# Feed-forward tiles and RMS steps with one SBUF operand, a fourth lane, and second turns ahead of the last begun chunk

### Which function is being tuned?

```python
def swiglu(h, w_in, w_out):
    gu = h @ w_in
    return (jax.nn.silu(gu[..., :D_FF]) * gu[..., D_FF:]) @ w_out
...
def first_block(x, ...):
    h = x
    for i in range(DEPTH):                       # layer 0: MLA mixer, layer 1: dilated mixer
        g = norm_g[i]
        hn = rms_norm(h, g[0])
        y = mixer(hn)
        h = h + rms_norm(y, g[1])
        h = h + rms_norm(swiglu(rms_norm(h, g[2]), ffn_w_in[i], ffn_w_out[i]), g[3])
        h = h + (p[i] @ ple_w_proj[i]) * jax.nn.sigmoid(h @ ple_w_gate[i])
    return h
...
def conv_ffn(h, w_up, ffn_conv_w, w_down):
    u = h @ w_up
    a, b = u[..., :D_FF_2], u[..., D_FF_2:]
    a = causal_dwconv(a, ffn_conv_w)             # three taps along the sequence
    return (jax.nn.gelu(a) * b) @ w_down
...
def second_block(x, ...):
    for l in range(DEPTH):                       # layers 2 and 3 of the kernel
        mix = hybrid_mixer(x, ...)               # retention, block attention, short convolution
        x = layer_norm(DN_ALPHA * x + mix, ln1_g[l], ln1_b[l])
        f = conv_ffn(x, w_up[l], ffn_conv_w[l], w_down[l])
        x = layer_norm(DN_ALPHA * x + f, ln2_g[l], ln2_b[l])
    return x

def reference(...):
    x = first_block(...)
    return second_block(x, ...)
```

### What was edited?

In the feed-forward tiles the up half is scaled and gated in place in its PSUM bank, and the high and low halves of the hidden tile are made from there, where before an SBUF tile (`conv`) held the product; there are four lanes of PSUM banks and SBUF tiles, not three. In the RMS step (`add_rms_y`) the gain is multiplied into the rows in PSUM, each half after its squares are summed and the second half among the Newton steps, and the last step reads the rows from PSUM, not from `t1`. The Newton steps on single columns become `tensor_scalar` with the other operands as scalars. Where a stage begins with token block 0 alone, the turn of block 1 now stands ahead of the last begun chunk; the gate stage begins three chunks that way, not two, and so do the mixers of layers 2 and 3. The turn of block 0 for the first two feed-forwards moves into the middle of the last block of the product with the output weights. The rows of the first tiles are waited for bank by bank. Left out of the diff below are a view of `lanes`, the semaphore that falls away, the same edit of the second `wo3`, a renamed counter, and ScalarE's copies of the mixers' banks, now one for each token block since a block's banks lie together.

```diff
@@ -27,7 +27,7 @@
 GROUP = 6
 LEAD = 3
 HOLD = 3
-LANES = 3
+LANES = 4
 
 MLA_Q, MLA_KV, NOPE, ROPE, MLA_V = 384, 256, 64, 32, 64
 MLA_A = MLA_Q + MLA_KV + ROPE
@@ -94,15 +94,14 @@
            T_FFN2: (4, 5, 2, 3), T_FFN3: (4, 5, 2, 3),
            T_RET2: (6, 7), T_RET3: (6, 7)}
 Y_AT = {("wo", 0): (3, 5), ("wo", 1): (0, 3), ("out", 0): (0, 6)}
-FFN_AT = (3, 5, 4, 4)
-ROWS_AT = {T_FFN0: ((3, 4), (7, 0)), T_DIL: ((4, 5), (6, 7)), T_FFN1: ((0, 1), (3, 4)),
+FFN_AT = (2, 4, 4, 4)
+ROWS_AT = {T_FFN0: ((3, 4), (7, 0)), T_DIL: ((4, 5), (6, 7)), T_FFN1: ((0, 1), (3, 5)),
            T_FFN2: ((0, 1, 6), (7, 0, 1)), T_FFN3: ((0, 1, 6), (7, 0, 1))}
 ROWS_BEFORE = {t: TB * sum(len(ROWS_AT[u][0]) for u in ROWS_AT if u < t) for t in ROWS_AT}
 R_AT = {T_FFN0: 7, T_DIL: 7, T_FFN1: 0}
 BIAS_AT = (0, 1, 2, 7)
 GAINED = (T_MLA, T_MLA_C, T_FFN0, T_DIL, T_FFN1)
 
-RMS_YS = (("wo", 0), ("out", 0), ("wo", 1), ("out", 1))
 YS = (("wo", 0), ("out", 0), ("proj", 0), ("wo", 1), ("out", 1), ("proj", 1), ("wo", 2), ("out", 2), ("wo", 3), ("out", 3))
 
 
...
@@ -453,11 +451,13 @@
 
             def begin(t, cs, cols, part):
 
+                last = len(cs) - 1
                 views = []
                 for k, c in enumerate(cs):
+                    if k == last:
+                        turn_block(t, 1)
                     views.append(chunk(c, cols))
                     part(k, *views[k], 0)
-                turn_block(t, 1)
                 for k, view in enumerate(views):
                     part(k, *view, 1).then_inc(chunk_used, 1)
 
@@ -465,23 +465,24 @@
 
 
                 held = len(ROWS_AT[t][0])
-                made = [0]
 
                 def part(k, hi, lo, tb):
                     tok = slice(tb * P, (tb + 1) * P)
-                    if tb == 1:
-                        pe.wait_ge(rows_copied, ROWS_BEFORE[t] + held)
+                    firsts, bank = ROWS_AT[t][0], ROWS_AT[t][tb][k]
+                    if tb == 1 and bank in firsts:
+                        pe.wait_ge(rows_copied, ROWS_BEFORE[t] + firsts.index(bank) + 1)
                     for kt in range(KT):
                         arrive(t, tb, kt)
-                        ins = split_x(psum[:, ROWS_AT[t][tb][k], 0:2 * P], xt_hi[:, kt, tok], xt_lo[:, kt, tok],
+                        ins = split_x(psum[:, bank, 0:2 * P], xt_hi[:, kt, tok], xt_lo[:, kt, tok],
                                       hi[:, kt, :], lo[:, kt, :], kt == 0, kt == KT - 1)
                     ins.then_inc(rows_made, 1)
 
                 views = []
                 for k in range(held):
+                    if k == held - 1:
+                        turn_block(t, 1)
                     views.append(chunk(c + k, 2 * P))
                     part(k, *views[k], 0)
-                turn_block(t, 1)
                 for k in range(held):
                     part(k, *views[k], 1)
                 for k in range(held):
@@ -604,16 +605,13 @@
                     arrive(t, tb, 4)
                     return wide_block(tb, m, hi, lo, PROJ_N, xt, gate_at)
 
-                begin(t, (C_GATE[l], C_GATE[l] + 1), D, gate_part)
-                gates = [chunk(C_GATE[l] + m, D) for m in (2, 3)]
-                for m in (2, 3):
-                    ins = wide_block(0, m, *gates[m - 2], PROJ_N, xt, gate_at)
-                ins.then_inc(gate0_ready, 1)
+                begin(t, range(C_GATE[l], C_GATE[l] + 3), D, gate_part)
+                gate3 = chunk(C_GATE[l] + 3, D)
+                wide_block(0, 3, *gate3, PROJ_N, xt, gate_at).then_inc(gate0_ready, 1)
                 pe.wait_ge(p_ready, l + 1)
                 proj = chunk(C_PROJ[l], D)
                 wide_block(0, 0, *proj, 1, ot, proj_at).then_inc(y0_ready, 1)
-                for m in (2, 3):
-                    wide_block(1, m, *gates[m - 2], PROJ_N, xt, gate_at).then_inc(chunk_used, 1)
+                wide_block(1, 3, *gate3, PROJ_N, xt, gate_at).then_inc(chunk_used, 1)
                 turn_block(then, 0)
                 wide_block(1, 0, *proj, 1, ot, proj_at).then_inc(chunk_used, 1)
 
@@ -736,8 +734,7 @@
             wo3 = wo_part(0, 3)
             wo3(0).then_inc(y0_ready, 1)
             wo2(1).then_inc(chunk_used, 1)
-            wo3(1).then_inc(chunk_used, 1)
-            turn_block(T_FFN0, 0)
+            wo3(1, lambda: turn_block(T_FFN0, 0)).then_inc(chunk_used, 1)
             ffn(0)
             ple(0, T_PLE0, T_DIL)
 
...
@@ -851,27 +847,31 @@
                 n = l - 2
                 c = C_MIX[l]
                 t = (T_MIX2, T_MIX3)[n]
-                def mix_part(half, hi, lo, tb):
+                def mix_bank(b, tb):
+                    return psum[:, b % 2 + 2 * tb, :]
+
+                def mix_part(k, hi, lo, tb):
+                    b, half = divmod(k, 2)
                     arrive(t, tb, 4 * half)
                     tok = slice(tb * P, (tb + 1) * P)
                     for j in range(4):
                         kt = 4 * half + j
-                        ins = split_x(psum[:, tb, :], xt_hi[:, kt, tok], xt_lo[:, kt, tok], hi[:, j, :], lo[:, j, :],
+                        ins = split_x(mix_bank(b, tb), xt_hi[:, kt, tok], xt_lo[:, kt, tok], hi[:, j, :], lo[:, j, :],
                                       kt == 0, kt == KT - 1)
                     return ins
 
-                begin(t, (c, c + 1), BANK, mix_part)
-                for b in range(1, 3):
-                    if b == 2:
+                begin(t, range(c, c + 3), BANK, mix_part)
+                for k in range(3, 6):
+                    b, half = divmod(k, 2)
+                    if k == 4:
                         pe.wait_ge(ret_copied, 3 * n + 1)
-                    for half in range(2):
-                        rows_product(c + 2 * b + half, BANK, range(4 * half, 4 * half + 4), xt,
-                                     [psum[:, 2 * (b % 2) + tb, :] for tb in range(TB)], half == 0, half == 1)
+                    rows_product(c + k, BANK, range(4 * half, 4 * half + 4), xt,
+                                 [mix_bank(b, tb) for tb in range(TB)], half == 0, half == 1)
                 for b in range(3):
                     tiles_product(c + 6 + b, 4 + b)
                 pe.wait_ge(ret_copied, 3 * n + 2)
                 for b, kts in enumerate((range(0, 3), range(3, 6), range(6, 8))):
-                    rows_product(c + 9 + b, RW, kts, xt, [psum[:, 2, 0:RW], psum[:, 3, 0:RW]], b == 0, b == 2)
+                    rows_product(c + 9 + b, RW, kts, xt, [psum[:, 1, 0:RW], psum[:, 3, 0:RW]], b == 0, b == 2)
 
                 pe.wait_ge(ret_roped, n + 1)
                 pe.wait_ge(ret_copied, 3 * n + 3)
...
@@ -999,9 +999,8 @@
                 else:
                     act.wait_ge(chunk_used, y_chunk(*y) + 1)
                 rows = y_rows(y, tb)
-                squares(tb, rows[:, 0:BANK], 2 * tb).then_inc(squared, 1)
-                act.wait_ge(y_gained, TB * RMS_YS.index(y) + tb + 1)
-                squares(tb, rows[:, BANK:], 2 * tb + 1, at=BANK).then_inc(squared, 1)
+                for half in range(2):
+                    squares(tb, rows[:, half * BANK:(half + 1) * BANK], 2 * tb + half, at=half * BANK).then_inc(squared, 1)
 
             def border(t, y, c, normed):
 
@@ -1011,18 +1010,20 @@
                         y_squares(y, tb)
                     if tb == 1:
                         ahead(c, LEAD)
-                        copy_rows(t, 0)
+                        copy_rows(t, 0, False)
                     turn_hi_block(t, xt_hi, tb)
                     if normed:
                         act.wait_ge(rows_ready, rows_of(t) + tb + 1)
                         h_squares(tb)
-                copy_rows(t, 1)
-
-            def copy_rows(t, tb):
+                copy_rows(t, 0, True)
+                copy_rows(t, 1, False)
+                copy_rows(t, 1, True)
+
+            def copy_rows(t, tb, last):
 
                 if t in ROWS_AT:
                     held = len(ROWS_AT[t][0])
-                    for k in range(held):
+                    for k in (held - 1,) if last else range(held - 1):
                         act.wait_ge(rows_made, ROWS_BEFORE[t] + tb * held + k + 1)
                         nc.scalar.activation(first_rows[:, k, tb, :], psum[:, ROWS_AT[t][tb][k], 0:2 * P],
                                              ACT.Copy).then_inc(rows_copied, 1)
...
@@ -1383,13 +1387,16 @@
                 for n in range(3):
                     for a, y, half, w in rounds:
                         if y.shape[-1] == 1:
-                            ins = v.scalar_tensor_tensor(w, y, y, half, ALU.mult, ALU.mult)
+                            ins = v.tensor_scalar(w, y, y, half, ALU.mult, ALU.mult)
                         else:
                             step(v.tensor_tensor(w, y, y, ALU.mult))
                             ins = v.tensor_tensor(w, w, half, ALU.mult)
                     step(ins)
                     for a, y, half, w in rounds:
-                        ins = v.scalar_tensor_tensor(y, w, 1.5, y, ALU.add, ALU.mult)
```

(63 more changed lines are left out.)

### What did one profiled run look like?

One profiled execution on the slowest core, in us unless ns is written; L12 is line 12 of the kernel. 1 busy time (PEld: TensorE's weight loads), 2 busy tenths in 40 slices (PEclk: granted clock), 3 DMA queues, 4 the chain that ended last, 5 costly groups with the idle time before them and its releaser, 6 DMA issues.

```text
span 1684.5 us, 24378 instructions
## 1 busy us (share of the span) xinstructions
PE 1524.0 (90%) x10238; PEld 1391.2 (83%) x10238; DVE 917.4 (54%) x1270; ACT 675.6 (40%) x829; POOL 1060.4 (63%) x255
## 2 busy tenths in 40 slices
PE   6897999989999999879999899779899997978897
PEld 5787999878999999779988789678888797878885
DVE  5456888233222322468871354568880448488843
ACT  5664333334443444543343445233334254233330
POOL 4264777954765556547778676446669575366684
PEclk8998999999999999989999899889999998989999
DMA  5364444544654555334555455234445553244451
GB/s 199 127 253 147 148 168 163 188 150 151 192 178 154 161 188 180 112 124 167 173 175 177 148 206 175 100 109 167 159 166 200 206 187 101 100 175 151 153 202 70
DMA packets 63382, 271.71 MB, mean 161 GB/s; under 512 B 5979, under 2 KB 28689, under 8 KB 36274
## 3 DMA queue, kind: packets, MB, share of 16 engines
q1 hardware_dynamic: 38300, 242.62, 42.1%
q10 hardware_dynamic: 24981, 27.61, 5.0%
HBM read 269.08 MB, written 8.21 MB: 165 GB/s over the span
## 4 chain that ended last, share of the span: by engine, by line
PE 53%; DVE 31%; issue 7%; ACT 7%; DVEq 1%; POOL 1%; DMA 0%; SPq 0%; ACTq 0%
PE psum L416 50%; DVE ht_hi L1496 9%; DVE lanes L1493 5%; ACT lanes L1039 2%; DVE h L1448 1%; PE psum L561 1%; DVE lanes L1484 1%; DVE lanes L1485 1%; DVE lanes L1483 1%; DVE newton L1386 1%; ACT w_hi L962 1%; DVE lanes L1492 1%; DVE lanes L1495 1%; PE psum L776 1%; DVE lanes L1477 1%
## 5 line engine op out<-in xcount | busy, mean ns | idle before, releaser
L408 POOL TENSOR_TENSOR w_lo<-raw,w_hi 128x2048 fp32r<-128x2048 f32 (+3 forms) x251 | 1060.2, 4249 | 599.6 <-ACT w_hi L962 599.3
L416 PE MATMUL psum<-xt_hi,w_hi 128*128 128x256 f32 x1792 | 518.7, 289 | 71.5 <-DVE ht_lo L1497 70.2
L416 PE MATMUL psum<-xt_lo,w_hi 128*128 128x256 f32 x1792 | 511.8, 286 | 0.0
L416 PE MATMUL psum<-xt_hi,w_lo 128*128 128x256 f32 x1792 | 511.4, 285 | 0.0
L962 ACT ACTIVATE w_hi<-raw 128x2048 fp32r<-128x2048 f32 (+3 forms) x251 | 438.2, 1752 | 162.7 <-DMA raw<-w_tail 94.2
L416 PEld LDWEIGHTS psum<-xt_hi,w_hi 128*128 128x128 f32 x1792 | 348.5, 194 | 85.1 <-DVE ht_lo L1497 77.6
L416 PEld LDWEIGHTS psum<-xt_lo,w_hi 128*128 128x128 f32 x1792 | 348.8, 195 | 0.1
L416 PEld LDWEIGHTS psum<-xt_hi,w_lo 128*128 128x128 f32 x1792 | 348.6, 195 | 0.0
L416 PE MATMUL psum<-w_hi,xt_hi 128*128 128x256 f32 (+3 forms) x600 | 205.5, 352 | 20.5 <-DVE xt_lo L1460 11.8
L416 PE MATMUL psum<-w_lo,xt_hi 128*128 128x256 f32 (+3 forms) x600 | 200.7, 343 | 0.0
L416 PE MATMUL psum<-w_hi,xt_lo 128*128 128x256 f32 (+3 forms) x600 | 200.4, 343 | 0.0
(11 more groups left out here) (203 smaller groups left out, 1491.8 us busy)
## 6 DMA issues: line engine op xcount, KB each, us to landing
raw<-w_tail SPq DMA_DIRECT2D x156, 1024.0 KB, 4.9
raw<-w_dil SPq DMA_DIRECT2D x24, 1024.0 KB, 4.9
raw<-w_mix SPq DMA_DIRECT2D x24, 1024.0 KB, 4.9
raw<-w_dil SPq DMA_DIRECT2D x16, 576.0 KB, 4.3
bias_tiles<-bias_rows ACTq DMA_DIRECT2D x1, 6912.0 KB
gbuf<-gain_rows ACTq DMA_DIRECT2D x12, 512.0 KB, 5.1
dbias<-bias_tiles ACTq DMA_DIRECT2D x16, 384.0 KB, 6.4
raw<-w_mla_a SPq DMA_DIRECT2D x3, 1024.0 KB, 7.7
```

The lines of the kernel that those rows point to most:

```text
L408: nc.gpsimd.tensor_tensor(w_lo[:, s, 0:width], raw[:, s, 0:width], w_hi[:, s, 0:width].bitcast(F32), ALU.subtract).then_inc(lo_split, 1)
L416: return nc.tensor.matmul(dst, lhsT, rhs, start=start, stop=stop)
```

### What were the times without the change?

| what | value |
|---|---|
| time, median of 3 runs | 1683.98 us (1683.36 to 1685.82) |
| the profiled execution, its own time | 1686.32 us |
| its span in the trace | 1684.5 us |
| mean granted TensorE clock | 0.959 of full speed |
| PE (TensorE matmuls) busy | 1524.0 us, 90% of the span |
| DVE (VectorE) busy | 917.4 us, 54% |
| ACT (ScalarE) busy | 675.6 us, 40% |
| POOL (GpSimd) busy | 1060.4 us, 63% |
| HBM read and written over the span | 165 GB/s |

### What was predicted before the run?

The prediction took VectorE, slow through SBUF operands, to bound the kernel where the change acts. 1684 less 68 (loops) less 18 (borders) made 1598 us; with perhaps a little more from the clock it said 1596, range 1576 to 1618.

### Did it help?

Faster: a run takes 5.9% less time than it did.

The changed kernel takes 1584.03 us (median of 4 runs, 1583.41 to 1584.99) against 1683.67 us for the kernel before beside it (1680.68 to 1685.82): a ratio of 0.941, 95% interval 0.9394 to 0.9426. That is 99.6 us less.

What follows compares the result with a forecast made beforehand.

Steps and rivals of the forecast that it cites:

- the SBUF operands: Feed-forward loops: VectorE slow through SBUF operands; SBUF-to-SBUF cast 1952 ns, like-sized subtraction with one PSUM operand 424 ns.
- the clock: TensorE's granted clock, 0.97 in a feed-forward loop: it could give a little more beyond the sum of 1598 us.
- The loops: Four feed-forward loops: VectorE falls below 3 us a tile, TensorE's 5.8 us becomes the limit, 66 to 70 us back.
- The fourth lane as mere slack: Feed-forward loops: a fourth lane adds slack once TensorE's 5.8 us a tile is the limit; no size of its own.
- Outside the loops: Borders between stages: 18 us back in all, for shorter waits, the overlap and single-column chains.
- the second token block's residual step: RMS step at four borders: reading PSUM instead of t1 (1285 against 3380 ns) brings the second block 2 to 4 us earlier.
- single-column chains: At the borders: counted with shorter waits and the overlap in the 18 us back; no size of their own.
- The waits that the new order was to trade: Borders: a begun chunk behind the second turn fills much of 11.8 us for turned tiles, costing some of 11.8 for rows.
- The rival, that writes to SBUF make VectorE slow: Loops stay as they are, early turns idle TensorE some 2.9 us at nine borders: 1710 us; slower given 0.02.

### Why was the prediction right, and which of its terms were mis-sized?

**The main cause.** The feed-forward tiles were bound by VectorE, and VectorE by GpSimd: steps with two SBUF operands, and the cast from SBUF to SBUF, waited until GpSimd's subtraction (4.6 us each) had ended. The changed steps on the up half read at most one operand from SBUF and do not wait (424 to 433 ns in all 88 tiles). The new tile body alone, in the kernel before, took 1610.6 us instead of 1684.5, which is 73.9 of the 99.6 us measured. With GpSimd's work cut to 64 columns of a chunk, the products with the weights' low halves left out and VectorE's old steps kept, the old cast took 294 ns instead of 1952 on average, and the loops ran at TensorE's pace without any change to VectorE. The prediction had the SBUF operands right; that they wait for GpSimd is what the timelines and the runs added.

**The whole sum: near, and in part by luck.** The prediction took 86 us from TensorE's waits and 2 us from its clock, and came to 1596 us; 1584 us were measured. By the spans, TensorE's idle time fell by 68.5 us, and the same 10238 matmuls took 32.9 us less. So the waits were put too high and the clock much too low, and the two misses had opposite signs.

**The loops: 66 to 70 us were predicted, 73 came, but not all of them from the wait.** The prediction read that TensorE waited 70.2 us for the low half of the hidden tile, that a tile took 6.4 us where TensorE was busy 5.8 us, and that VectorE would fall below 3 us a tile. VectorE went from 100.7 to 36.8 us in 18 tiles, 2.0 us a tile (3.6 us less, where 4 were forecast), and a tile takes 5.76 us, with TensorE busy all the time. The reading of 5.8 us was loose: the stretch held 832 matmuls, 17.3 tiles' worth, some at the lower clock. The pace is right all the same, since 48 starts 0.12 us apart make 5.76 us. In the four loops TensorE's idle time fell by 59.1 us, from 70.2 to 11.1: a wait of 5.6 us for the weights' low half is left near the start of each convolved loop. The other 14.1 us are matmuls that became shorter (177.4 to 173.1 us in the first loop), where the granted clock went from 0.98 to 1.00.

**The fourth lane as mere slack: right.** Alone it gave 1678.2 us. It moved TensorE's waits from the hidden tile's low half (70.2 us before) to the weights' low half (68.4 us), since ScalarE and GpSimd prepare the weights behind the gates, and the gates wait for VectorE. With the new tile body the loops take 700.4 us on three lanes and 701.6 on four.

**Outside the loops: 18 us were predicted from shorter waits, and 28 came, two thirds of it from the clock.** The prediction took 2 to 4 us for the second token block's residual step at each of four borders and the rest for overlap and single-column chains. Of the 28.2 us that the span lost outside the loops, 9.4 are idle time of TensorE and 18.8 are shorter matmuls. So the term for waits was about twice too large, and the clock, granted "a little more", is the term that was too small. At such a border TensorE had run matmuls at the lower level of its clock. PE's timeline in the kernel before, at the first border, shows

```profile
138.23 0.28 PE L416 MATMUL psum<-w_hi,xt_hi 128*128 128x256 f32 x1
138.35 0.29 PE L416 MATMUL psum<-w_lo,xt_hi 128*128 128x256 f32 x1
138.47 0.39 PE L416 MATMUL psum<-w_hi,xt_lo 128*128 128x256 f32 x1
138.65 0.42 PE L416 MATMUL psum<-w_hi,xt_hi 128*128 128x256 f32 x1
138.87 0.41 PE L416 MATMUL psum<-w_lo,xt_hi 128*128 128x256 f32 x1
139.08 0.41 PE L416 MATMUL psum<-w_hi,xt_lo 128*128 128x256 f32 x1
```

The starts are 0.12 us apart, and from 138.65 on some 0.21, behind a stretch in which TensorE had waited for block 0; that is the step from 2.4 to 1.2 GHz. The stretch from the first row to the first tile, before and then after (us, busy time of PE, PEld, DVE, ACT, POOL, then PEclk, DMA share, GB/s):

```profile
132.61:160.08 27.47, 20.91 (x132) 19.51 (x131) 16.44 (x51) 12.20 (x30) 4.61 (x1) 0.81 0.21 76
```

```profile
130.38:152.55 22.17, 16.90 (x132) 15.87 (x133) 13.18 (x50) 11.96 (x30) 4.54 (x1) 1.00 0.26 97
```

The granted clock went from 0.81 to 1.00, and 4.0 of the 5.3 us are the same 132 matmuls. An estimate for the whole span agrees: by the mean granted clock, 0.959 and 0.982, some 138 us before and 57 us after passed at the lower level, and 81 us at 0.21 us a matmul in place of 0.12 cost some 35 us.

**What made the borders shorter.** A border is the passage from one stage to the next, where the rows `h` are made and turned. Putting the RMS steps back into the changed kernel cost 20.4 us, of which 11.0 us are idle time of TensorE and 7.7 us longer matmuls in the spans. Putting the order of turns back cost 10.1 us at the median. That is 30.5 us where 25.7 us lie outside the new tile body, so the two overlap. In the RMS step the 3380 ns that the prediction read were a mean of 1.3 us for the first token block and 5.5 us for the second; the second became 1.3 us, 4.2 us earlier at each border. The single-column chains gave little: a pair of their steps takes 0.48 us on average after and took 0.55 before. How the 20.4 us divide among these steps no run separates.

**The waits that the new order was to trade: traded almost one for one.** The prediction had a begun chunk behind the second turn fill the wait for turned tiles, at some cost in waits for rows. With the order put back alone, waits for turned tiles were 19.7 us, not 4.2, but waits for rows 6.0 us, not 19.2, and TensorE's idle time was 92.5 us against 92.0. What the order gives, 8.2 of 8.7 us of span, is shorter matmuls. One of its four runs, at a granted clock of 0.981, took 1585.5 us; the others, at 0.975, took 1593.7 to 1594.8 us. Why the clock stayed up in that run is open.

**The rival, that writes to SBUF make VectorE slow: it fell.** Both halves of the hidden tile are still written to SBUF, and both steps take 425 ns.

### What carries over to other kernels?

When one and the same vector instruction takes 0.4 us at its shortest and 4 us at its longest, lay its timeline beside GpSimd's: if it ends where GpSimd's instruction ends, the cure is an operand in PSUM, not less arithmetic. Split a gain into TensorE's idle time and its busy time: here 32.9 of 101.4 us were matmuls that became shorter, so a wait of TensorE is priced with the matmuls behind it, which may run at the lower clock. And before adding a buffer, ask whether the engine that frees it also sets the pace of what comes next; here a fourth lane only gave the wait another name.

### What did the runs show of the hardware beyond what was expected?

A single-column step was held up as well: the old Newton step with two SBUF columns took 209 ns at least, 219 at the median and 4655 at most; in the new form, with the other operands as scalars, it took 264 to 276 ns. So the new form costs 54 ns more where nothing is in the way and never waited.

GpSimd's own subtraction did not get shorter when VectorE stopped colliding with it: 4655 ns before and 4632 ns after, for 2048 columns.

The same collisions stay in the mixers of layers 2 and 3, here in the changed kernel, beside the kernel with GpSimd nearly idle:

```profile
L1552 DVE TENSOR_TENSOR t<-ret,rcos 128x384 f32<-128x384 f32 x4 | 16.5, 4122 | 32.8 <-ACT ret L1301 32.8
...
L1553 DVE TENSOR_TENSOR t<-ret,rsin 128x384 f32<-128x384 f32 x4 | 16.0, 3992 | 0.0
```

```profile
L1544 DVE TENSOR_TENSOR t<-ret,rcos 128x384 f32<-128x384 f32 x4 | 2.2, 559 | 34.4 <-ACT ret L1299 34.4
L1545 DVE TENSOR_TENSOR t<-ret,rsin 128x384 f32<-128x384 f32 x4 | 2.2, 551 | 0.0
```

The two mixers were 26 us shorter there than in the changed kernel (112.9 and 120.3 against 124.7 and 134.3 us). That bounds what the same cure could bring in them, since that run also took GpSimd's work out of the weights' path; it was not tried.
